# Weight sums of down tiles on VectorE, norm sums of first pairs on GpSimd, and other issue orders in an eight-core decoder step

## The chip, the cores and the metric

The kernel runs on the eight cores of one Trainium2 chip. Every core runs the same program on its own prompt sequence and its own share of the sample tokens; no core waits for another. The time is the device time of the slowest core in microseconds (us). Each core has TensorE (PE) for matmuls, VectorE (DVE), ScalarE (ACT) and GpSimd (POOL) for element-wise work, SyncE (SP) for issuing transfers, and 16 DMA engines. The two queues of transfers that matter here are SP's and GpSimd's: an engine issues its transfers in the order of its own instructions.

## The reference, cut to what matters

The network has two layers of width 1024. In each layer a SwiGLU FFN (hidden width 2816), a token mixer (layer 0: pooling and convolution, "even"; layer 1: a gated convolution of width 3, "odd"), a second FFN and a gated input embedding ("ple") are added to the residual `x`; a last norm gives the output.

```python
def swiglu(h, w_gate_up, w_down):
    gu = h @ w_gate_up
    gate, up = gu[..., :D_FF], gu[..., D_FF:]
    return (jax.nn.silu(gate) * up) @ w_down
...
def odd_mixer(h, sc_prefix, w_in, sc_weight, w_out):
    proj = h @ w_in
    gb, gc, xv = ...
    conv, new_sc = causal_depthwise_conv(gc * xv, sc_prefix, sc_weight)
    return (gb * conv) @ w_out, new_sc
...
    x = x + 0.5 * swiglu(rmsnorm(x, norm_ffn[i, 0]), w_ffn_gate_up[i, 0], w_ffn_down[i, 0])
    ...                                     # mixer on rmsnorm(x, norm_mix[i])
    x = x + 0.5 * swiglu(rmsnorm(x, norm_ffn[i, 1]), w_ffn_gate_up[i, 1], w_ffn_down[i, 1])
    gate = jax.nn.sigmoid(rmsnorm(x, norm_ple[i]) @ w_ple_gate[i])
    emb = rmsnorm(p[i].astype(x.dtype) @ w_ple_proj[i], norm_ple_proj[i])
    x = x + gate * emb
y = rmsnorm(x, norm_final)
```

## The kernel before

Tokens lie along the free dimension: per core four blocks of 512 prompt tokens (0 to 3) and one block of 128 sample tokens (`SB`). `x` stays on chip in f32; the normalised copies are `h` (bf16, for mixers and ple) and `hh` (f16, for the FFNs).

An FFN runs in two passes over pairs of blocks: the first over blocks 0 and 1 (p = 0), the second over 2 and 3 with the sample block (p = 1). A pass has two halves of the hidden rows, of 12 and 10 chunks. A half first takes one gate-up tile ("gu") per chunk and then four down tiles ("dn"). Both use a scheme that needs seven products for four quarters of a weight tile instead of eight, for which four sums of quarters are formed. For a down tile (class `Down`) the products are `p1` (quarter 0), `p5` (quarter 3, which the second sum overwrites), and then those with the sums 5, 1, 6 and 4 and quarter 2; each has 6 or 5 matmuls of 512 columns, accumulates in a PSUM bank and is added to `x` by one VectorE instruction (L584, `x<-ps,x`). The products of a tile share a bank, so the third may add to it only when the first has been read out.

Weights. In the first pass a tile is loaded raw, in f32 and cast to f16, by a transfer of GpSimd's queue (`ringh<-wts`), into a ring of 72 units of 256 columns, which holds some four or five tiles. `WStream.combine` (L707 ff) then forms the four sums on GpSimd (L580, `ringh<-ringh`, 512 wide for gate-up tiles, 768 or 640 for down tiles) and stores the seven quarters to memory (`wsum<-ringh`, SP's queue); the second pass loads them from there (`ringh<-wsum`, SP's queue) and needs no sum. Some tiles of the next FFN are summed ahead of their first pass ("presums", `presum` and `next_piece`, L729 ff): stage "norm" during second passes, with two buffers `stgn`, and stage "zone" in the odd mixer, with three buffers `stgz` of 256 columns; GpSimd's queue loads a piece, GpSimd sums it, SP's queue stores it. Which tiles come first is given by the list `EARLY` (L433). A presummed tile is loaded like one of a second pass.

Norms. Class `Norm` (L821) squares the chunks of a block on ScalarE, adds the squares (mode "dve" on VectorE, "pool" on GpSimd, L577 or L580 `scr<-scr,sq`; mode "pe" by TensorE with a matrix of ones), and after the inverse root writes the eight outputs (L584, `h<-x,par,scr` or `hh<-x,par,scr`) at a spacing `space`.

The order of each engine's instructions is written at build time: a planner walks through the program in TensorE's order and puts work that is deferred (`defer`, `at_time`) on its engine when its due time in planned TensorE time has come, or when something needs it (`ensure`). At run time an engine executes its list in that order and waits at semaphores. So a number such as `space` moves instructions and their waits, not times directly.

Mixers. `odd_mixer` (L1475) takes eight column tiles of the input projection for five blocks; `lead_order(8, 2)` says that every block first does two tiles and that the rest goes tile by tile over all blocks. For the sample block a tile loads a state (`scr<-st_sc`, SP's queue) and stores one (`o_sc_s`, SP's queue). In `ple` (L1531) each pair (`mo`, block) has ten matmuls and two VectorE instructions.

## Time and profile before

Runs: 2579.47, 2611.12 and 2758.97 us, median 2611.12. The profiled execution took 2588.32 us; its slowest core is core 2 with a span of 2586.8 us, the others have 2555.9 to 2579.1.

| engine | busy us | share of the span |
|---|---|---|
| PE | 2417.4 | 93% |
| DVE | 1787.9 | 69% |
| ACT | 995.6 | 38% |
| POOL | 906.1 | 35% |

| stage | from us | length | PE busy |
|---|---|---|---|
| layer 0 FFN 1, first pass, with the start | 0 | 283.5 | 233.9 |
| layer 0 FFN 1, second pass | 283.5 | 233.8 | 233.8 |
| even mixer | 517.3 | 196.1 | 191.9 |
| layer 0 FFN 2, first pass | 713.4 | 230.2 | 206.7 |
| layer 0 FFN 2, second pass | 943.6 | 240.6 | 238.4 |
| ple of layer 0 | 1184.2 | 100.1 | 88.7 |
| layer 1 FFN 1, first pass | 1284.3 | 225.6 | 208.9 |
| layer 1 FFN 1, second pass | 1509.9 | 233.6 | 233.6 |
| odd mixer | 1743.5 | 264.0 | 245.0 |
| layer 1 FFN 2, first pass | 2007.5 | 221.2 | 206.7 |
| layer 1 FFN 2, second pass | 2228.7 | 240.6 | 238.4 |
| ple of layer 1 | 2469.3 | 100.6 | 90.1 |
| end | 2569.9 | 16.9 | 1.3 |

The first table sums over the span; the second shows that TensorE's idle time is not spread evenly. A wait is put down to the event that released it; one for several events to the last of them.

### The profile page before, as it was taken

Reading aid. Unit: us, or ns where it says so; the run is one execution under the profiler, and the core shown is the slowest. Engines: PE = TensorE matmul, PEld = TensorE weight load, DVE = VectorE, ACT = ScalarE, POOL = GpSimd, SP = SyncE. Lnnn points to the kernel's source line nnn. Section 1 sums busy time; section 2 is a strip of 40 time slices with the busy share of each in tenths; the row PEclk is TensorE's granted clock in tenths of the full one; section 3 lists DMA queues with packets and bytes.
Section 4 is the critical chain, followed back from the end, with each engine's and each line's share of the span. In section 5 each row is a group of like instructions: output and inputs, shape, how many; then the busy total and the mean of one; then the engine's idle time right before and its main releaser. Section 6 shows DMA issues by size and latency. Waiting matters only on the chain.

```text
span 2586.8 us, 36160 instructions; the slowest of 8 cores (2555.9 to 2586.8 us)
## 1 busy us (share of the span) xinstructions
PE 2417.4 (93%) x13470; PEld 1155.1 (45%) x13470; DVE 1787.9 (69%) x2901; ACT 995.6 (38%) x1755; POOL 906.1 (35%) x899
## 2 busy tenths in 40 slices
PE   7788999999999889999898999998999989999996
PEld 3333455544444345544443345553444434455443
DVE  6859665766785676477884866576776767664877
ACT  3234433346651334244551342332333514432354
POOL 1567743112246844310035844311543143200000
PEclk9899999999999999999999999999999999999998
DMA  7697668535457877853047877753860465534413
GB/s 148 164 218 189 139 172 239 145 96 108 102 159 189 204 226 222 228 159 70 29 143 186 217 240 210 227 138 66 145 124 26 131 178 161 174 117 150 117 34 130
DMA packets 118161, 395.72 MB, mean 153 GB/s; under 512 B 13664, under 2 KB 57184, under 8 KB 109664
## 3 DMA queue, kind: packets, MB, share of 16 engines
q1 hardware_dynamic: 83664, 295.55, 34.3%
q0 software_dynamic: 33600, 96.74, 23.4%
q8 instruction: 106, 1.74, 0.3%
q10 hardware_dynamic: 720, 1.11, 0.1%
q14 instruction: 71, 0.58, 0.1%
HBM read 355.47 MB, written 124.39 MB: 186 GB/s over the span
## 4 chain that ended last, share of the span: by engine, by line
PE 63%; DVE 12%; DMA 10%; POOL 8%; issue 4%; ACT 2%; POOLq 0%; SPq 0%; ACTq 0%; DVEq 0%
PE ps L614 63%; DMA ringh<-wts 7%; POOL ringh L580 6%; DVE hh L584 2%; DVE x L584 2%; DVE h L584 2%; DVE scr L577 2%; DMA wsum<-stgz 1%; DVE scr L584 1%; DVE hih L577 1%; DMA wsum<-ringh 1%; ACT scr L571 1%; POOL stgz L580 1%; DMA scr<-st_sc 1%; ACT L569 1%
## 5 line engine op out<-in xcount | busy, mean ns | idle before, releaser
L571 ACT ACTIVATE scr<-ps 128x512 f32<-128x512 f32 (+1 forms) x814 | 436.9, 543 | 694.1 <-PE ps L614 675.7
L614 PE MATMUL ps<-hh,ringh 128*128 128x512 f16 (+1 forms) x3744 | 686.8, 335 | 6.4 <-DMA ringh<-wts 6.0
L614 PE MATMUL ps<-h,ring 128*128 128x512 bf16 (+1 forms) x2420 | 475.9, 353 | 29.1 <-DVE scr L584 9.8
L614 PE MATMUL ps<-ht,ringh 128*128 128x512 f16 x2016 | 475.1, 382 | 25.6 <-POOL ringh L580 11.9
L580 POOL TENSOR_TENSOR ringh<-ringh 128x512 f16<-128x512 f16 (+2 forms) x320 | 434.2, 1359 | 147.7 <-DMA ringh<-wts 111.0
L584 DVE SCALAR_TENSOR_TENSOR x<-ps,x 128x512 f32<-128x512 f32 (+1 forms) x512 | 319.6, 637 | 224.7 <-PE ps L614 223.9
L614 PEld LDWEIGHTS ps<-hh,ringh 128*128 128x128 f16 x3744 | 325.9, 98 | 325.8 <-DMA ringh<-wts 6.5
L577 DVE TENSOR_TENSOR scr<-ps,scr 128x512 f32<-128x512 f32 x525 | 354.5, 683 | 161.5 <-PE ps L614 150.7
L577 DVE TENSOR_TENSOR hih<-ps,scr 128x512 f16<-128x512 f32 x352 | 242.7, 690 | 182.2 <-PE ps L614 162.9
L614 PE MATMUL ps<-hih,ringh 128*128 128x512 f16 x1408 | 330.2, 381 | 27.0 <-DMA ringh<-wts 18.6
L614 PEld LDWEIGHTS ps<-h,ring 128*128 128x128 bf16 x2420 | 219.5, 99 | 271.1 <-issue 16.2
L614 PEld LDWEIGHTS ps<-ht,ringh 128*128 128x128 f16 x2016 | 195.1, 98 | 273.3 <-POOL ringh L580 17.8
L571 ACT ACTIVATE sq<-x 128x512 bf16<-128x512 f32 (+1 forms) x330 | 179.0, 556 | 301.8 <-DVE x L584 217.4
L614 PE MATMUL ps<-hit,ringh 128*128 128x512 f16 x1056 | 263.9, 396 | 20.3 <-POOL ringh L580 19.6
L580 POOL TENSOR_TENSOR hit<-hih,hih 128x512 f16<-128x512 f16 x77 | 90.3, 1174 | 541.8 <-DVE hih L577 488.3
L614 PEld LDWEIGHTS ps<-hih,ringh 128*128 128x128 f16 x1408 | 136.2, 98 | 191.5 <-DMA ringh<-wts 22.0
L571 ACT ACTIVATE scr<-scr 128x512 f32<-128x512 f32 x189 | 118.7, 628 | 239.6 <-DVE scr L577 239.5
L614 PEld LDWEIGHTS ps<-hit,ringh 128*128 128x128 f16 x1056 | 104.8, 101 | 157.0 <-POOL ringh L580 27.6
L580 POOL TENSOR_TENSOR stgn<-stgn 128x512 f16<-128x512 f16 x120 | 140.1, 1168 | 43.8 <-DMA stgn<-wts 35.5
L571 ACT ACTIVATE ps<-scr 128x512 f32<-128x512 f32 x168 | 101.0, 601 | 38.5 <-DVE scr L577 38.2
L577 DVE TENSOR_TENSOR hit<-hih,hit 128x512 f16<-128x512 f16 x176 | 102.1, 580 | 8.7
L640 POOL DMA_DIRECT2D ringh<-wts x88 | 49.2, 562 | 166.1 <-PE ps L614 148.1
(120 smaller groups left out, 1804.2 us busy)
## 6 DMA issues: line engine op xcount, KB each, us to landing
ringh<-wsum SPq DMA_DIRECT2D x120, 896.0 KB, 5.9
wsum<-ringh SPq DMA_DIRECT2D x40, 896.0 KB, 6.0
ringh<-wts POOLq DMA_DIRECT2D x56, 512.0 KB, 8.5
wsum<-stgn SPq DMA_DIRECT2D x30, 896.0 KB, 8.6
wsum<-ringh SPq DMA_DIRECT2D x16, 1344.0 KB, 7.5
ringh<-wsum SPq DMA_DIRECT2D x16, 1344.0 KB, 7.8
wsum<-ringh SPq DMA_DIRECT2D x16, 1120.0 KB, 6.3
ringh<-wsum SPq DMA_DIRECT2D x16, 1120.0 KB, 5.6
```

The source lines that it names most:

```text
L569: e.preload_act_table_set(tset)
L571: return e.activation(out=out, in_=in_, func=func, **kw)
L577: S.op("dve", lambda e: e.tensor_tensor(out=out, in0=in0, in1=in1, op=op), reads=[in0, in1], writes=[out])
L580: S.op("pool", lambda e: e.tensor_tensor(out=out, in0=in0, in1=in1, op=op), reads=[in0, in1], writes=[out])
L584: S.op("dve", lambda e: e.scalar_tensor_tensor(out=out, in0=in0, scalar=scalar, in1=in1, op0=op0, op1=op1), reads=rd, writes=[out])
L614: ins = e.matmul(o_, l, r, start=st, stop=sp, skip_group_check=cont)
L640: return S.op(eng, lambda e: e.dma_start(out=out, in_=in_), reads=[in_], writes=[out], dma_sem=sem, dma_total=total, extra_deps=extra)
```

## The change

1. `combine` forms the sums of down tiles on VectorE; those of gate-up tiles stay on GpSimd.
2. The norms at the end of an FFN's first pass (blocks 0 and 1) add their squares on GpSimd instead of VectorE.
3. The norm outputs of blocks 2 and 3 are spaced 2.2 and 3.5 of planned time instead of the default 0.7.
4. The odd mixer's order has every block do four tiles first instead of two.
5. Presums: stage "norm" has pace 12.5 and latency 11.0 instead of 15.0 and 13.0; a new stage "tail" with one buffer of 256 columns runs in the even mixer, with loads and stores on GpSimd's queue; the stores of stage "zone" move from SP's queue to GpSimd's.
6. `EARLY` lists gate-up tiles 0 to 6, then the even ones from 8 to 20, then 21, 19 and so on down to 7.
7. In `ple` the sample block alternates with block 2, and block 3 comes alone at the end.
8. The loads of `x` for blocks 2, 3 and `SB` in the first pass are due every 4.0 instead of 3.0, and their norms later.

The line numbers after L433 differ by one to three between the two kernels: L577, L580, L584, L598 and L640 before are L578, L581, L585, L599 and L641 of the change.

```diff
--- before.py
+++ after.py
@@ -34,7 +34,7 @@
 PAIRS = ((0, 1), (2, 3))
 RUNIT = 256
 NRUNIT = 72
-ZBYTES = 12288
+ZBYTES = 12544
 
 PCOL = {}
 _pc = 0
@@ -430,7 +430,7 @@
     H = [at(f"h{b}", [128, 8, BLK[b]], BF16, HAR[b], HB[b]) for b in range(NB)]
     H16 = [at(f"hh{b}", [128, 8, BLK[b]], F16, HAR[b], HB[b]) for b in range(NB)]
     HRAW = [H[2], H[3]]
-    EARLY = [("gu", m) for m in range(8)] + [("gu", m) for m in range(8, 22, 2)] + [("gu", m) for m in range(9, 22, 2)]
+    EARLY = [("gu", m) for m in list(range(7)) + list(range(8, 22, 2)) + list(range(21, 6, -2))]
     EARLY += [("dn", i, q) for q in range(2) for i in range(2)]
     HTS = alloc("hts", [128, 4, NSAMP], F16)
     hid0 = cur[0]
@@ -479,6 +479,7 @@
     PT.append(at("pt2", [128, 2, NSAMP], BF16, "zone", zo + 4096))
     STAGES = {
         "norm": [at(f"stgn{i}", [128, 7 * 512], F16, HAR[i], HB[i]) for i in range(2)],
+        "tail": [at("stgt", [128, 7 * 256], F16, "zone", zo + 4096)],
         "zone": [at(f"stgz{i}", [128, 7 * 256], F16, "zone", zone + i * 3584) for i in range(3)],
     }
     PAR = alloc("par", [128, NPAR], F32)
@@ -709,10 +710,11 @@
             n = wt_off[stored(k)][1]
             q = n // 4
             a = [t[:, j * q:(j + 1) * q] for j in range(7)]
-            pool_tt(a[4], a[0], a[3], ALU.subtract)
-            pool_tt(a[3], a[3], a[2], ALU.add)
-            pool_tt(a[5], a[3], a[0], ALU.subtract)
-            pool_tt(a[6], a[1], a[5], ALU.subtract)
+            tt = dve_tt if k[0] == "dn" else pool_tt
+            tt(a[4], a[0], a[3], ALU.subtract)
+            tt(a[3], a[3], a[2], ALU.add)
+            tt(a[5], a[3], a[0], ALU.subtract)
+            tt(a[6], a[1], a[5], ALU.subtract)
             if k[-1] == 0:
                 so = sum_off[stored(k)]
                 self.kept[stored(k)] = [dma("sp", d_ws[:, so:so + 7 * q], t[:, 0:7 * q], f"ssem{pl[0]}",
@@ -1170,7 +1172,7 @@
                 if (l, f) != (1, 1):
                     nl, nf = (l, 1) if f == 0 else (1, 0)
                     t0 = 0.0 if l or f else 50.0
-                    at_time(pe_t[0] + t0, lambda: W.presum("norm", nl, nf, 15.0, 13.0, 1.3, "sp", 165.0 - t0), ("next",))
+                    at_time(pe_t[0] + t0, lambda: W.presum("norm", nl, nf, 12.5, 11.0, 1.3, "sp", 165.0 - t0), ("next",))
             for pi, part in enumerate(HPARTS):
                 h = len(part) // 2
                 fin = pi == len(HPARTS) - 1
@@ -1187,7 +1189,7 @@
                         gu_sample(a, j, h)
                 nm = None
                 if fin:
-                    nm = {b: Norm(b, gnext, "pe" if p else "dve", None if p else 2.5, 0.0 if p else 195.0)
+                    nm = {b: Norm(b, gnext, "pe" if p else "pool", (2.2, 3.5)[b % 2] if p else 2.5, 0.0 if p else 195.0)
                           for b in PAIRS[p]}
                     nm[SB] = Norm(SB, gnext, "pe")
                 keys = [("dn", l, f, pi, q, p) for q in range(4)]
@@ -1250,6 +1252,7 @@
 
     def even_mixer(gnext):
         thold.add(0)
+        W.presum("tail", 0, 1, 15.0, 7.0, 0.9, "pool", 105.0)
         dve_memset(U[:, :, 0:30], 0.0)
         dve_memset(PTAIL[:, :, :], 0.0)
 
@@ -1474,11 +1477,11 @@
 
     def odd_mixer(gnext):
         thold.add(0)
-        at_time(pe_t[0] + 30.0, lambda: W.presum("zone", 1, 1, 5.0, 7.0, 0.9, "sp", 100.0), ("next",))
+        at_time(pe_t[0] + 30.0, lambda: W.presum("zone", 1, 1, 5.0, 7.0, 0.9, "pool", 100.0), ("next",))
         for t in XSCR:
             sfree(t)
         dve_memset(ZTAIL[:, :, :], 0.0)
-        order, last = lead_order(8, 2)
+        order, last = lead_order(8, 4)
         for oi, (c, b) in enumerate(order):
             n = BLK[b]
             ensure(("n", b))
@@ -1529,7 +1532,7 @@
     def ple(l, gnext):
         wp = kview(W.get(("plep", l)), 2)
         order = [(mo, b) for b in range(2) for mo in range(3)] + [(mo, b) for b in range(2) for mo in range(3, 8)]
-        order += [(mo, 2) for mo in range(8)] + [(mo, b) for mo in range(8) for b in (3, SB)]
+        order += [(mo, b) for mo in range(8) for b in (2, SB)] + [(mo, 3) for mo in range(8)]
         nm = {}
         for mo, b in order:
             n = BLK[b]
@@ -1552,7 +1555,7 @@
                     ALU.mult, ALU.add)
             sfree(th)
             nm[b].chunk(mo, 2.8)
-            if b == SB and mo == ch[-1]:
+            if b == 3 and mo == ch[-1]:
                 W.done(("pleg", l, ch))
         W.done(("plep", l))
         W.close()
@@ -1585,11 +1588,11 @@
     for c in range(8):
         at_time(33.0 + 0.8 * c, lambda c=c: raw[1].chunk(c), ("raw", 1))
     for i, (b, c) in enumerate((b, c) for b in range(2, NB) for c in range(8)):
-        at_time(75.0 + 3.0 * i, lambda b=b, c=c: load_x(b, c, (last_pe[0],)), ("x", b))
+        at_time(75.0 + 4.0 * i, lambda b=b, c=c: load_x(b, c, (last_pe[0],)), ("x", b))
     n0 = [Norm(b, "norm_ffn00", "pe", 2.0) for b in range(NB)]
     for b in range(2, NB):
         for mo in range(8):
-            at_time((105.0, 130.0, 155.0)[b - 2] + 2.0 * mo, lambda b=b, mo=mo: n0[b].chunk(mo, 0.0), ("n", b))
+            at_time((110.0, 142.0, 172.0)[b - 2] + 2.0 * mo, lambda b=b, mo=mo: n0[b].chunk(mo, 0.0), ("n", b))
     first = [(j, b) for b in range(2) for j in range(NRAW)]
     arrive = {(1, 0): 19.0, (2, 0): 22.5, (3, 0): 27.0, (4, 0): 30.5, (5, 0): 34.0, (6, 0): 37.5, (7, 0): 41.0, (0, 1): 44.5}
     for l in range(2):
```

Three places show how the instructions stand. In the rows a tile's name carries its buffer's number; `hih` and `hit` are the hidden rows and their sums, `x_43` and `x_44` the residual of blocks 0 and 1.

VectorE at the start of the down tiles in layer 0's second FFN, first pass, first half. Before:

```order
L584 SCALAR_TENSOR_TENSOR x_43<-ps,x_43 128x512
L577 TENSOR_TENSOR hih_59<-ps,scr_116 128x512
L577 TENSOR_TENSOR hit<-hih_59,hit 128x512
L584 SCALAR_TENSOR_TENSOR x_44<-ps,x_44 128x512
L584 SCALAR_TENSOR_TENSOR x_43<-ps,x_43 128x512
L584 SCALAR_TENSOR_TENSOR x_44<-ps,x_44 128x512 x2
L584 SCALAR_TENSOR_TENSOR x_43<-ps,x_43 128x512
L584 SCALAR_TENSOR_TENSOR x_44<-ps,x_44 128x512 x3
```

Of the change:

```order
L578 TENSOR_TENSOR ringh<-ringh 128x768 x4
L585 SCALAR_TENSOR_TENSOR x_43<-ps,x_43 128x512
L578 TENSOR_TENSOR hih_59<-ps,scr_118 128x512
L578 TENSOR_TENSOR hit<-hih_59,hit 128x512
L585 SCALAR_TENSOR_TENSOR x_44<-ps,x_44 128x512
L578 TENSOR_TENSOR ringh<-ringh 128x768 x4
L585 SCALAR_TENSOR_TENSOR x_43<-ps,x_43 128x512
L585 SCALAR_TENSOR_TENSOR x_44<-ps,x_44 128x512 x2
L585 SCALAR_TENSOR_TENSOR x_43<-ps,x_43 128x512
L585 SCALAR_TENSOR_TENSOR x_44<-ps,x_44 128x512 x3
L585 SCALAR_TENSOR_TENSOR x_43<-ps,x_43 128x512 x2
L585 SCALAR_TENSOR_TENSOR x_44<-ps,x_44 128x512 x2
```

Four times four sums now stand among the evacuations: the first before the first evacuation, the second two evacuations later; the third follows on the last row shown, and like the fourth, seven evacuations on, it stands where a tile's evacuations end and the next one's begin.

GpSimd around the same place. Before:

```order
L640 DMA ringh<-wts 128x2048
L580 TENSOR_TENSOR ringh<-ringh 128x512 x12
L640 DMA ringh<-wts 128x3072 x2
L580 TENSOR_TENSOR ringh<-ringh 128x768 x4
L640 DMA ringh<-wts 128x3072
L580 TENSOR_TENSOR ringh<-ringh 128x768 x4
L640 DMA ringh<-wts 128x3072
L580 TENSOR_TENSOR ringh<-ringh 128x768 x4
L640 DMA ringh<-wts 128x2048
L580 TENSOR_TENSOR ringh<-ringh 128x768 x4
L640 DMA ringh<-wts 128x2048 x2
L580 TENSOR_TENSOR ringh<-ringh 128x512 x4
```

Of the change:

```order
L581 TENSOR_TENSOR ringh<-ringh 128x512 x4
L581 TENSOR_TENSOR hit<-hih_60,hih_59 128x512
L641 DMA ringh<-wts 128x2048
L581 TENSOR_TENSOR ringh<-ringh 128x512 x8
L641 DMA ringh<-wts 128x3072 x4
L641 DMA ringh<-wts 128x2048 x2
L581 TENSOR_TENSOR ringh<-ringh 128x512 x4
L581 TENSOR_TENSOR hit<-hih_60,hih_59 128x512 x2
L641 DMA ringh<-wts 128x2048
L581 TENSOR_TENSOR ringh<-ringh 128x512 x4
L581 TENSOR_TENSOR hit<-hih_60,hih_59 128x512
L641 DMA ringh<-wts 128x2048
```

The sums of 768 are gone, and the four loads of 128x3072 stand one behind the other. In that whole pass GpSimd has 9 groups of four sums of 128x512 in place of 14; in layer 1's first FFN 9 in place of 11, in its second none, where also one of the eight down tiles is summed ahead. Over the program 31 down tiles are summed on VectorE.

VectorE in the odd mixer's first tiles, where the norm outputs of block 2 (`h_50`), block 3 (`h_51`) and the sample block (`h_52`) stand; `yc` rows end a mixer tile of a block. Before:

```order
L577 TENSOR_TENSOR yc_79<-scr_119,scr_120 128x512
L584 SCALAR_TENSOR_TENSOR h_52<-x_47,par,scr_116 128x128 x7
L584 SCALAR_TENSOR_TENSOR h_51<-x_46,par,scr_118 128x512
L584 SCALAR_TENSOR_TENSOR h_52<-x_47,par,scr_116 128x128
L584 SCALAR_TENSOR_TENSOR h_51<-x_46,par,scr_118 128x512 x4
L598 COPY xscr_85<-ztail 128x2
L577 TENSOR_TENSOR xscr_85<-ps,xscr_84 128x512
L598 COPY ztail<-xscr_85 128x2
L584 SCALAR_TENSOR_TENSOR xscr_86<-xscr_85,par,xscr_86 128x512 x2
L577 TENSOR_TENSOR yc_79<-xscr_86,xscr_87 128x512
L584 SCALAR_TENSOR_TENSOR h_51<-x_46,par,scr_118 128x512
L584 SCALAR_TENSOR_TENSOR h_50<-x_45,par,scr_122 128x512
```

Of the change:

```order
L578 TENSOR_TENSOR yc_79<-scr_120,scr_122 128x512
L585 SCALAR_TENSOR_TENSOR h_52<-x_47,par,scr_123 128x128 x7
L585 SCALAR_TENSOR_TENSOR h_51<-x_46,par,scr_117 128x512
L585 SCALAR_TENSOR_TENSOR h_52<-x_47,par,scr_123 128x128
L599 COPY xscr_85<-ztail 128x2
L578 TENSOR_TENSOR xscr_85<-ps,xscr_84 128x512
L599 COPY ztail<-xscr_85 128x2
L585 SCALAR_TENSOR_TENSOR xscr_86<-xscr_85,par,xscr_86 128x512 x2
L578 TENSOR_TENSOR yc_79<-xscr_86,xscr_87 128x512
L585 SCALAR_TENSOR_TENSOR h_51<-x_46,par,scr_117 128x512
L585 SCALAR_TENSOR_TENSOR h_50<-x_45,par,scr_121 128x512 x2
L585 SCALAR_TENSOR_TENSOR h_51<-x_46,par,scr_117 128x512
```

The outputs of blocks 2 and 3 are no longer in one piece: between the first and the last of block 3 five mixer tiles pass now, and one did before. In the same stage SP's queue before has 20 stores `wsum<-stgz` among 16 state transfers, for instance

```order
L640 DMA wsum<-stgz_100 128x7x256
L640 DMA wsum<-stgz_101 128x7x256
L640 DMA wsum<-stgz_99 128x7x256
L640 DMA wsum<-stgz_100 128x7x256
L640 DMA xscr_87<-st_sc 128x32
L640 DMA o_sc_s<-xscr_87 128x32
L640 DMA wsum<-stgz_101 128x7x256
L640 DMA wsum<-stgz_99 128x7x256
```

and with the change the state transfers alone:

```order
L641 DMA xscr_84<-st_sc 128x32
L641 DMA o_sc_s<-xscr_84 128x32
L641 DMA xscr_88<-st_sc 128x32
L641 DMA o_sc_s<-xscr_88 128x32
L641 DMA scr_118<-st_sc 128x32
L641 DMA o_sc_s<-scr_118 128x32
```

The stores stand on GpSimd's queue now, each ahead of the next sums.

## Rows read from the trace of the kernel before

**Rows 1.** The page, first lines, whole span: busy time, share, instructions.

```profile
PE 2417.4 (93%) x13470; PEld 1155.1 (45%) x13470; DVE 1787.9 (69%) x2901; ACT 995.6 (38%) x1755; POOL 906.1 (35%) x899
```

**Rows 2.** Stages: window, length, PE, PEld, DVE, ACT, POOL busy, PEclk, DMA, GB/s.

```profile
0.00:283.50 283.50, 233.91 (x999) 98.94 (x1000) 207.89 (x312) 94.97 (x157) 143.90 (x129) 0.95 0.77 179
283.50:517.30 233.80, 233.80 (x1480) 122.35 (x1481) 149.97 (x260) 86.14 (x159) 99.17 (x104) 1.00 0.66 174
...
713.40:943.60 230.20, 206.69 (x934) 90.17 (x932) 164.59 (x234) 78.56 (x132) 141.33 (x122) 0.99 0.71 185
...
1743.50:2007.50 264.00, 245.01 (x1298) 116.49 (x1296) 182.65 (x310) 86.13 (x166) 104.36 (x126) 0.97 0.47 92
```

**Rows 3.** Waits of TensorE, whole span: total us, times, longest.

```profile
PE ps L614 <- DMA ringh<-wts: 38.5, 10, 12.8
PE ps L614 <- POOL ringh L580: 31.6, 20, 4.8
PE ps L614 <- DVE scr L584: 17.7, 8, 4.4
...
PE ps L614 <- DVE x L584: 8.9, 6, 2.8
```

**Rows 4.** Waits of TensorE, layer 0's second FFN, first pass.

```profile
PE ps L614 <- POOL ringh L580: 17.6, 8, 4.8
```

**Rows 5.** Waits of TensorE, the first stage.

```profile
PE ps L614 <- DMA ringh<-wts: 26.3, 5, 12.8
PE ps L614 <- POOL ringh L580: 4.5, 4, 1.7
```

**Rows 6.** Instructions by form, whole span: busy us, mean ns, idle before.

```profile
L580 POOL TENSOR_TENSOR ringh<-ringh 128x768 f16<-128x768 f16 x64 | 105.1, 1642 | 47.1 <-DMA ringh<-wts 39.5 <-POOL ringh L580 1.1
...
L580 POOL TENSOR_TENSOR ringh<-ringh 128x640 f16<-128x640 f16 x64 | 98.1, 1533 | 63.6 <-DMA ringh<-wts 56.3 <-POOL ringh L580 1.2
...
L580 POOL TENSOR_TENSOR stgz<-stgz 128x256 f16<-128x256 f16 x80 | 62.0, 776 | 22.9 <-DMA stgz<-wts 14.7
...
L580 POOL TENSOR_TENSOR scr<-scr,sq 128x512 f32<-128x512 f32 x36 | 43.1, 1197 | 98.4 <-ACT sq L571 95.5 <-POOL scr L580 1.6 <-ACT h L571 0.6
...
L577 DVE TENSOR_TENSOR scr<-scr,sq 128x512 f32<-128x512 f32 x48 | 41.5, 872 | 0.0
```

**Rows 7.** Timeline, down tiles of layer 0's second FFN: start, us, engine.

```profile
796.32 4.43 PE L614 MATMUL ps<-hit,ringh 128*128 128x512 f16 x12 [4.75 <-POOL ringh L580]
...
807.27 0.69 DVE L584 SCALAR_TENSOR_TENSOR x<-ps,x 128x512 f32<-128x512 f32 x1 [0.60 <-PE ps L614]
```

**Rows 8.** Sums of hidden rows on VectorE, whole span: ns min/median/max.

```profile
L577 DVE TENSOR_TENSOR hit<-hih,hit x176: 410/425/2298, 89.9 to 2426.1; 128x512 f16<-128x512 f16 x176
L577 DVE TENSOR_TENSOR hih<-hih x88: 411/419/1858, 90.3 to 2424.3; 128x512 f16<-128x512 f16 x88
```

**Rows 9.** The same by form, layer 0's second FFN, first pass.

```profile
L577 DVE TENSOR_TENSOR hit<-hih,hit 128x512 f16<-128x512 f16 x22 | 17.9, 813 | 0.9
L577 DVE TENSOR_TENSOR hih<-hih 128x512 f16<-128x512 f16 x11 | 14.6, 1323 | 0.0
```

**Rows 10.** Waits of all engines, odd mixer: total us, times, longest.

```profile
ACT scr L571 <- DMA scr<-st_sc: 36.8, 4, 11.8
...
PE ps L614 <- ACT xscr L571: 7.4, 2, 4.1
...
PE ps L614 <- DVE h L584: 6.7, 1, 6.7
...
PE ps L614 <- ACT scr L571: 3.4, 2, 3.0
```

**Rows 11.** Timeline of VectorE, odd mixer.

```profile
1750.90 7.93 DVE L584 SCALAR_TENSOR_TENSOR h<-x,par,scr 128x128 bf16<-128x128 f32 x13
```

**Rows 12.** Timeline of SP's queue, odd mixer.

```profile
1802.09 22.93 SPq L640 DMA_DIRECT2D wsum<-stgz  x4
```

**Rows 13.** The chain that ended last, its end: start, us, engine.

```profile
2574.31 1.93 DVE x L584 x7
```

## The prediction

> **What bounds the kernel now.** I read the page's first part, then the busy table by stages, then the waits of TensorE, first of the whole span and then stage by stage, and last the rows of single instructions where a wait sits. TensorE is busy for 2417.4 us of a span of 2586.8 [rows 1], so at its present work no more than 169 us can be won, and the reader should ask of every part of the change which piece of those 169 it touches. The table says where they lie [rows 2]: the passes over blocks 2 and 3 have none (233.80 busy of 233.80), while the first passes lose 23.5 us in layer 0's second FFN (206.69 of 230.20) and the odd mixer 19.0 (245.01 of 264.00). The waits name who was late [rows 3]: loads of raw weights 38.5 us, weight sums on GpSimd 31.6, VectorE in L584 for `scr` 17.7 (the ple stages), then smaller ones. In layer 0's second FFN the sums take 17.6 of the loss [rows 4]; of the load waits 26.3 lie in the first pass of all, where nothing can be summed in advance [rows 5].
>
> **The change part by part.** Durations are those of the profiled execution, so the sum stands against its 2588.3 us. The three runs are 2579.5, 2611.1 and 2759.0; the lower two have a mean of 2595.3, 7 us above the profiled one. I add these 7 at the end.
>
> *Sums of the down tiles to VectorE.* GpSimd loses all sums 640 wide and 60 of the 64 that are 768 wide (one tile is now summed in advance): 98.1 + 60 x 1.642 = 197 us of its 906 [rows 1, 6]. The wait at 796.32 in layer 0's second FFN is such a place: TensorE stands 4.75 us for a sum [rows 7]. The order shows a second relief, nine raw gate-up tiles instead of fourteen there. Of 31.6 us I take back 26: all but the 4.5 of the first pass and one more. Ends: nothing and -31.6.
>
> What it costs: the sums stand on VectorE's queue right behind the last evacuation of the tile before and in front of the first evacuation of their own. The tile's second product (`p5`) reads the quarter that the second of the four sums writes. A product takes 1.30 us of TensorE (0.69 of evacuation and 0.60 of idling, [rows 7]); so `p5` can begin 0.69 + 2c behind the previous evacuation's start, where TensorE would want it after 1.30: a stall of 2c - 0.61 per tile, c being one sum. The trace has no sum of this width on VectorE. The nearest rows are the 512-wide sums there, 0.411 at the least [rows 8], which scaled by width gives 0.62 for 768; with part of it fixed I take 0.55. That is 0.49 x 31 tiles = 15 us. From c = 1.2 or so the evacuation of `p1` (0.69 + 4c + 0.69) is late for the product that adds to the same bank too, which adds 2c - 1.91. Ends: 0 (sums issued before they are wanted) and 45 (c = 1.0).
>
> Here a row speaks against me: the same 512-wide sums took up to 1.858 us, and the sum `hit<-hih,hit` had a mean of 0.813 in layer 0's second FFN [rows 8, 9], against a minimum of 0.410, while GpSimd was working. The Trainium skill, page "SBUF — State Buffer", section "Who interferes with whom", says that a VectorE instruction with two SBUF inputs contends with a GpSimd instruction that reads SBUF, and that the one that comes second waits for the whole of the other. The stretched rows agree with that. By that rule the sums would stretch wherever GpSimd works beside them. I hold against it that GpSimd's 197 us leave, so much of what VectorE collided with is gone; the rule's case, held to the full, is the second rival: +73 in place of -41.
>
> *Loads behind the sums.* GpSimd's queue issues the raw loads, and now passes no sum of a down tile before the next issue. But a load is issued when the ring frees, and then takes its time; I take -3 of the 12.2 us outside the first pass. Ends: 0 and -12.
>
> *Norm sums of first pairs to GpSimd.* 56 adds leave VectorE, at up to 0.872 some 12 us for each of four passes, and cost GpSimd 1.197 each, 17 us per pass, in room that the down sums' 50 us left [rows 6]. Of TensorE's 8.9 us for `x` on VectorE [rows 3] I take -3. One load issue now stands behind an add that waits for a square of ScalarE: +2. Ends of the two together: -9 and +8.
>
> *Odd mixer.* TensorE waits once for `h`, 6.7 us [rows 10], behind 13 norm outputs in a row, which held VectorE for 7.93 us [rows 11]. With four tiles ahead on every block and the far blocks' outputs 2.2 and 3.5 apart, the order shows them between the mixer's own instructions. I take -6. The stores of summed pieces leave SP's queue: it stood 22.93 us on four of them, ahead of a state load [rows 12], and ScalarE waited 36.8 us in four times for such loads [rows 10]. TensorE's waits for ScalarE there, 7.4 in `xscr` and 3.4 in `scr`, follow from that; I take -9 of 10.8. What is late next is GpSimd, which now holds store, landing and next load of a side; a piece costs it 4 x 0.776 us [rows 6] and nobody here waits for the pieces. Together -15. Ends: +5 (a weight load behind a store that has not landed) and -18.
>
> *Ple order.* VectorE bounds these stages where two kinds of block alternate, and TensorE waits 17.7 us for it [rows 3]. With the sample block put beside block 2 and block 3 alone at the end, the work is the same and its lumps are other ones: -6, ends +6 and -17. In the tail the sample's seven outputs (1.93 us, [rows 13]) come before the last block's: -2.
>
> *The tail stage in the even mixer.* Eight pieces on GpSimd, 4 x 0.776 us each [rows 6], beside a mixer that loses little. With one buffer, the next load waits until the store has landed, and GpSimd's queue with it, ring loads too: +3, ends 0 and +12. *Loads and norms of x* at 4.0 instead of 3.0: -2, ends -8 and +8.
>
> *Clock.* The mean granted clock was 0.95 of the upper level (2.4 GHz) in the first stage and 0.97 in the odd mixer [rows 2]. One point of it on the odd mixer's 245 us is 2.5 us. Fewer pauses give back some: -4, ends 0 and -10.
>
> Sum: -26 + 15 - 3 - 3 + 2 - 15 - 6 - 2 + 3 - 2 - 4 = **-41**, so 2547 in a profiled execution and **2554** as the runs stand.
>
> **The rivals.**
>
> 1. *VectorE takes GpSimd's place as the late one.* For it: VectorE is the second busiest engine at 69% [rows 1], and every sum stands in front of evacuations. If each sum takes 0.39 more (0.813 less 0.425, the mean in the disturbed stretch and the median, [rows 8, 9]), c is 0.94, the stall 1.27 and the price 39 us instead of 15; GpSimd, held up in turn, gives back only half of the 26. That is -41 + 24 + 13 = -4: 2584, and no change. Against it: GpSimd is much freer. Chance 0.22.
>
> 2. *The sums collide for good: slower.* The sums of the down tiles on VectorE meet gate-up sums, pieces and norm adds on GpSimd. The in-place sum `hih<-hih` had a mean of 1.323 in layer 0's second FFN, 0.91 above its undisturbed 0.411 [rows 8, 9]; with 0.91 on every sum c is 1.46, the stall 2 x 1.46 - 0.61 + 2 x 1.46 - 1.91 = 3.3 us and the price 103 us. The waits for GpSimd stay, for it is blocked too; the other terms are -30. That gives +73: 2661. It decides for slower than 2% (+52) where 31 x (4c - 2.52) passes 82, from c = 1.29. Against it: that mean was taken beside a GpSimd that was adding without pause. Chance 0.08.
>
> 3. *The load waits go with the sums.* For it: ring loads are issued by the engine that did the sums. If all 12.2 us outside the first pass go and 13 of the 26.3 within it, that is 22 more: 2525. Against it: a load is issued only when its ring place is free, which no edit changes. Chance 0.20.
>
> That the change does not move what it says is excluded by the order.
>
> **How the numbers follow.** My forecast has 0.50. The two per cent that a measurement of this kernel can tell from no change are 52 us: faster means below 2536 in the profiled execution. The forecast's centre lies 11 us short of that and its terms are uncertain by some 40, so 0.22 of its 0.50 is faster; with rival 3 that makes 0.42. Within 2% are the other 0.28 and rival 1: 0.50. Slower is rival 2: 0.08. The predicted time is the forecast's, 2554. The low end takes rival 3 (2532 with the 7) and most of the gain ends of the odd mixer and of ple below it, 2505; the high end is rival 1 (2591 with the 7) and half of the tail stage's and the x loads' upper ends, 2605. Rival 2 stays out.
>
> **What would show it.** Right: in the table of layer 0's second FFN, GpSimd's busy time falls by about 50 us and the first passes' idle time shrinks; no wait of TensorE for sums on GpSimd over 2 us outside the first pass; VectorE's ring sums of 768 near 0.55 us with waits of TensorE for them near 15 us in all; no wait for `h` over 1 us in the odd mixer, and no load of sample state over 5 us late. Wrong: ring sums on VectorE with a mean over 0.9 us; TensorE's waits on VectorE's sums above 40 us; a new wait for weights in either mixer; or load waits that fall far below 35 us.

## The result and the profile after

The change is faster by 0.6%: the ratio to the kernel before is 0.994, with a 95% interval of 0.992 to 0.996; the profiled execution took 2573.85 us. In some executions the cores of one die, sometimes of both, show a lower granted clock and take some per cent longer (2901.36 us is one of the change); the ratios here are formed without those. The forecast was a change of -41 us, to 2554; 0.6% is -16 us. So the direction was right and the size two to three times too large.

The page's first lines after (core 6, the slowest), answering to [rows 1]:

```profile
PE 2404.5 (93%) x13470; PEld 1152.2 (45%) x13470; DVE 1798.0 (70%) x2969; ACT 999.8 (39%) x1757; POOL 823.7 (32%) x885
```

GpSimd lost 82 us and VectorE gained 10, with little effect on TensorE's share. The stages tell more. This table gives the length of each, from the last matmul of one to that of the next, as the median over the eight cores of a profiled execution; the second ple stage is taken to the end of the program (the expectations below count it without that tail). "Sums alone" is the experiment with that one edit, and the last column is the version that the experiments led to.

| stage | before | after | difference | sums alone | best |
|---|---|---|---|---|---|
| layer 0 FFN 1, first pass, with the start | 279.6 | 274.5 | -5.1 | 272.4 | 273.4 |
| even mixer | 196.4 | 218.3 | **+21.9** | 196.3 | 196.2 |
| layer 0 FFN 2, first pass | 228.0 | 216.0 | -12.0 | 221.2 | 221.8 |
| ple of layer 0 | 99.9 | 96.6 | -3.3 | 100.0 | 96.7 |
| layer 1 FFN 1, first pass | 224.5 | 212.3 | -12.2 | 218.5 | 213.0 |
| odd mixer | 257.8 | 262.9 | **+5.1** | 259.6 | 249.5 |
| layer 1 FFN 2, first pass | 211.9 | 212.3 | +0.4 | 210.6 | 210.7 |
| ple of layer 1, to the end | 115.4 | 112.9 | -2.5 | 114.6 | 112.9 |
| the four second passes | 952.7 | 955.0 | +2.3 | 950.9 | 954.0 |

The first passes gave back 29 us, the mixers took 27. In the busy table (columns as in [rows 2]) the even mixer of before, and of core 6 of the change the even mixer, layer 0's second FFN's first pass and the odd mixer read:

```profile
517.30:713.40 196.10, 191.86 (x1511) 92.71 (x1510) 127.62 (x235) 115.64 (x196) 38.74 (x56) 1.00 0.45 105
```

```profile
511.20:732.40 221.20, 198.93 (x1514) 94.56 (x1512) 132.54 (x233) 115.73 (x195) 81.10 (x104) 0.95 0.54 118
732.40:949.60 217.20, 205.03 (x930) 90.19 (x928) 164.50 (x255) 78.06 (x131) 76.80 (x76) 0.98 0.71 186
...
1738.90:2002.30 263.40, 243.45 (x1299) 116.07 (x1298) 194.56 (x310) 85.87 (x166) 130.51 (x153) 0.97 0.46 95
```

In the even mixer TensorE is busy for 198.9 of 221.2 us at a mean clock of 0.95 of the upper level; before it was 191.9 of 196.1 at 1.00. Some 18 us of the loss are pauses, 7 are matmuls that took longer at the lower clock.

TensorE's waits over the whole span, answering to [rows 3]:

```profile
PE ps L615 <- DMA ringh<-wts: 20.6, 9, 12.6
PE ps L615 <- ACT scr L572: 19.8, 12, 10.7
PE ps L615 <- DVE ringh L578: 18.3, 12, 3.8
PE ps L615 <- ACT sq L572: 18.2, 15, 3.9
PE ps L615 <- DVE x L585: 16.0, 14, 2.8
PE ps L615 <- DVE scr L585: 10.9, 12, 2.2
...
PE ps L615 <- DVE x L578: 8.2, 4, 7.1
PE ps L615 <- ACT xscr L572: 7.8, 4, 5.2
PE ps L615 <- POOL ringh L581: 6.4, 5, 1.8
PE ps L615 <- DVE u L585: 5.5, 2, 4.3
PE ps L615 <- DMA rr<-u: 5.5, 2, 5.0
```

The sums on GpSimd went from 31.6 to 6.4, the loads from 38.5 to 20.6. In their place stand the sums on VectorE (18.3); in the even mixer `x` in L578 (8.2, where L577 of before had 1.1) and two waits that before did not have, `u` and `rr<-u`; and ScalarE's `scr` (19.8 for 10.8), 10.7 of it in one wait in the odd mixer.

The ring sums on VectorE by form, and the sums of hidden rows, answering to [rows 6, 8]:

```profile
L578 DVE TENSOR_TENSOR ringh<-ringh 128x640 f16<-128x640 f16 x64 | 43.4, 677 | 2.9 <-DMA ringh<-wts 1.2
L578 DVE TENSOR_TENSOR ringh<-ringh 128x768 f16<-128x768 f16 x60 | 33.4, 556 | 7.0 <-DMA ringh<-wts 5.5
...
L578 DVE TENSOR_TENSOR hih<-hih x88: 410/418/1376, 91.3 to 2412.5; 128x512 f16<-128x512 f16 x88
```

At 768 columns a sum took 0.556 us where the prediction took 0.55. At 640, where the norm adds of GpSimd run beside them, it took 0.677, more than the wider one; the experiment with those adds back on VectorE has 0.490.

**Where the even mixer's time went.** Timelines of GpSimd, VectorE and TensorE (columns as in [rows 7]):

```profile
524.36 4.21 POOL L581 TENSOR_TENSOR stgt<-stgt 128x256 f16<-128x256 f16 x4 [12.93 <-DMA stgt<-wts]
529.41 0.98 POOL L641 DMA_DIRECT2D wsum<-stgt  x1 [0.84 <-POOL stgt L581]
535.25 0.78 POOL L641 DMA_DIRECT2D stgt<-wts  x1 [4.86 <-DMA wsum<-stgt]
536.02 0.21 POOL L602 COPY scr<-ptail 128x16 f32<-128x16 f32 x1
...
536.27 0.69 DVE L578 TENSOR_TENSOR h<-scr 128x512 bf16<-128x512 f32 x1 [6.49 <-POOL scr L602]
...
549.54 1.04 PE L615 MATMUL ps<-h,ring 128*128 128x512 bf16 x2 [4.33 <-DVE u L585]
```

GpSimd stands 12.93 us until a piece has come, sums it and issues its store, then stands another 4.86 us until that has landed, because the next load wants the same buffer. Behind all this in its order are the mixer's copies of 16 columns (`ptail`). VectorE needs the first and idles 6.49 us; its backlog reaches TensorE 13 us later. The waits of all engines in the mixer show the sum of it, and that GpSimd waited as long for pieces to come as for stores to land:

```profile
POOL stgt L581 <- DMA stgt<-wts: 36.5, 6, 12.9
POOL stgt L641 <- DMA wsum<-stgt: 33.5, 7, 9.2
...
DVE h L578 <- POOL scr L602: 30.2, 4, 11.9
```

In the mixer of before VectorE waited 1.6 us for these copies:

```profile
DVE h L577 <- POOL ptail L601: 1.6, 2, 1.4
```

**Where the odd mixer's time went.** The wait for `h` of 6.7 us [rows 10] is gone, and this took its place: ScalarE and TensorE at the four sample tiles that now follow one another.

```profile
1847.80 0.40 ACT L572 ACTIVATE scr<-xscr,par 128x128 f32<-128x128 f32 x1 [12.74 <-DMA xscr<-st_sc]
...
1848.42 23.93 PE L615 MATMUL ps<-h,ring 128*128 128x512 bf16 x120 [10.68 <-ACT scr L572]
```

The state load had been issued at 1834.64, right behind the state store of the sample tile before it, on a queue that held only state transfers, and landed 13.1 us later:

```profile
1834.25 0.34 SPq L641 DMA_DIRECT2D o_sc_s<-xscr  x1
1834.64 0.47 SPq L641 DMA_DIRECT2D xscr<-st_sc  x1
```

The kernel before had one such load, too. The first of the four waits that make up ScalarE's 36.8 us [rows 10] is for a load that was issued before the 22.93 us of stores [rows 12] and had no store of a piece right in front of it; the other three loads (waits of 11.75, 3.13 and 10.37 us) did come behind such stores.

```profile
1798.72 0.53 SPq L640 DMA_DIRECT2D scr<-st_sc  x1
...
1810.63 0.40 ACT L571 ACTIVATE scr<-scr,par 128x128 f32<-128x128 f32 x1 [11.50 <-DMA scr<-st_sc]
```

On this core of the change the eight state loads took 3.3, 13.1, 12.0, 8.7, 2.7, 3.7, 1.8 and 1.6 us to land. While each of the three late ones was under way, GpSimd's queue moved 1.8 to 2.3 MB; beside each of the others it moved at most 0.7 MB. In before the late one stood beside 2.3 MB. That goes together; no run shows that it is the cause.

### The profile page after: what moved, and what is told of

The parts are those of the page before. It is cut to its first block, busy times and chain, and to the rows that moved or that the text cites. A ratio compares the mean times of both kernels' runs of the same rounds, so it can differ in the third digit from the quotient of the medians.

```text
span 2572.1 us, 36197 instructions; the slowest of 8 cores (2548.0 to 2572.1 us)
## 1 busy us (share of the span) xinstructions
PE 2404.5 (93%) x13470; PEld 1152.2 (45%) x13470; DVE 1798.0 (70%) x2969; ACT 999.8 (39%) x1757; POOL 823.7 (32%) x885
## 4 chain that ended last, share of the span: by engine, by line
PE 66%; DVE 18%; DMA 7%; issue 4%; ACT 3%; POOL 2%; SPq 0%; ACTq 0%; DVEq 0%; POOLq 0%
PE ps L615 66%; DMA ringh<-wts 3%; DVE x L585 3%; DVE h L585 2%; DVE hh L585 2%; DVE ringh L578 2%; DVE scr L585 2%; DVE scr L578 2%; POOL ringh L581 1%; DVE hih L578 1%; DMA wsum<-ringh 1%; DMA stgt<-wts 1%; ACT L570 1%; ACT scr L572 1%; DVE ht L578 1%
## 5 line engine op out<-in xcount | busy, mean ns | idle before, releaser
L578 DVE TENSOR_TENSOR scr<-ps,scr 128x512 f32<-128x512 f32 x524 | 357.4, 687 | 172.0 <-PE ps L615 160.3
L585 DVE SCALAR_TENSOR_TENSOR x<-ps,x 128x512 f32<-128x512 f32 (+1 forms) x512 | 319.0, 638 | 188.3 <-PE ps L615 187.2
L578 DVE TENSOR_TENSOR hih<-ps,scr 128x512 f16<-128x512 f32 x352 | 243.0, 690 | 169.9 <-PE ps L615 154.3
L615 PE MATMUL ps<-hih,ringh 128*128 128x512 f16 x1408 | 328.4, 380 | 13.1 <-DVE x L585 9.1
L615 PE MATMUL ps<-hit,ringh 128*128 128x512 f16 x1056 | 258.0, 388 | 25.4 <-DVE ringh L578 18.3
L581 POOL TENSOR_TENSOR hit<-hih,hih 128x512 f16<-128x512 f16 x77 | 90.4, 1175 | 459.9 <-DVE hih L578 377.2
L581 POOL TENSOR_TENSOR ringh<-ringh 128x512 f16<-128x512 f16 x160 | 196.1, 1228 | 28.8 <-DMA ringh<-wts 10.8
L581 POOL TENSOR_TENSOR stgn<-stgn 128x512 f16<-128x512 f16 x140 | 163.3, 1167 | 93.8 <-DMA stgn<-wts 83.7
L581 POOL TENSOR_TENSOR scr<-scr,sq 128x512 f32<-128x512 f32 x84 | 98.7, 1181 | 172.1 <-ACT sq L572 166.6
L641 POOL DMA_DIRECT2D ringh<-wts x79 | 43.9, 558 | 335.7 <-PE ps L615 263.2
```

The costliest lines, as they stand in the source:

```text
L578: S.op("dve", lambda e: e.tensor_tensor(out=out, in0=in0, in1=in1, op=op), reads=[in0, in1], writes=[out])
L581: S.op("pool", lambda e: e.tensor_tensor(out=out, in0=in0, in1=in1, op=op), reads=[in0, in1], writes=[out])
L585: S.op("dve", lambda e: e.scalar_tensor_tensor(out=out, in0=in0, scalar=scalar, in1=in1, op0=op0, op1=op1), reads=rd, writes=[out])
L615: ins = e.matmul(o_, l, r, start=st, stop=sp, skip_group_check=cont)
L641: return S.op(eng, lambda e: e.dma_start(out=out, in_=in_), reads=[in_], writes=[out], dma_sem=sem, dma_total=total, extra_deps=extra)
```

## The experiments

Each run shares its runs of the kernel before; ratios are to those. Stage lengths are again medians over the cores, as in the table above.

**Without the even mixer's presum stage**

```
-        W.presum("tail", 0, 1, 15.0, 7.0, 0.9, "pool", 105.0)
```

> The change without the presum stage in the even mixer. Theory A (GpSimd's queue, which waits for the landing of each piece's store in its one buffer, holds up the copies that VectorE and then TensorE need): the even mixer falls from some 218 us to within 2 of the 196 of before, its waits of TensorE from some 20 us to under 4; layer 0's second FFN has four more raw tiles in its first pass and grows by 2 to 6 us; in all 14 to 20 us less than the change, a ratio to before near 0.987. Rival B (the spaced norm outputs of blocks 2 and 3 delay VectorE there): the mixer stays above 212 us and the total within 5 us of the change.

Even mixer 196.6 us instead of 218.3, layer 0's second FFN's first pass 221.4 instead of 216.0; the median core's span 2543.3 instead of 2558.6. There is no ratio: one execution alone of this run, the profiled one of 2554.59 us, can be compared.

```profile
517.60:714.20 196.60, 190.45 (x1495) 92.80 (x1512) 127.18 (x233) 115.91 (x196) 37.62 (x56) 1.00 0.45 103
```

The clock is back at 1.00. The stage cost 21.7 us and was worth 5.4. Theory A's numbers hold, B falls.

**The same stage at half the pace**

```
-        W.presum("tail", 0, 1, 15.0, 7.0, 0.9, "pool", 105.0)
+        W.presum("tail", 0, 1, 27.0, 14.0, 0.9, "pool", 105.0)
```

> The change with the even mixer's presum stage at a pace of 27 and a latency of 14 instead of 15 and 7: four pieces (two tiles) instead of eight, whose loads stand behind the mixer's copies on GpSimd's queue instead of in front of them. Theory A (the wait for the landing of a store, with the copies behind it): the even mixer falls from some 218 to 196 to 202 us. Rival J (GpSimd's work on the pieces itself): half the pieces cost half, some 207 us. Layer 0's second FFN's first pass lies between 216 and 221 us.

Even mixer 203.5, the FFN's pass 221.8; ratio 0.992 (0.989 to 0.996). With half the pieces a third of the cost is left: 1.5 us above A's band and 3.5 below J's number. In the trace the second load is issued behind the first block's copies instead of in front of them, and so are the sums of the second and the third piece, which wait for their loads, behind those of a block; the third load still stands in front of a block's copies. VectorE waits for copies once, behind the first piece, and TensorE's longest waits are those for `rr<-u`:

```profile
DVE h L578 <- POOL scr L602: 8.3, 1, 8.3
PE ps L615 <- DMA rr<-u: 4.5, 2, 2.3
```

So the place in GpSimd's order counts (A), but the run changed the number of pieces with it and does not part A from J.

These few pieces also bought nothing in the FFN that follows.

**Two tiles ahead in the odd mixer**

```
-        order, last = lead_order(8, 4)
+        order, last = lead_order(8, 2)
```

> The change with two instead of four tiles ahead in the odd mixer. Theory C (four sample tiles in a row put four state loads and five ring loads at one moment; the state loads land late): the wait of 8 to 11 us on ScalarE at the sample tiles goes or halves, the odd mixer falls from some 262 us to 253 to 257, the total by 5 to 9 us. Rival D (the stores of pieces on GpSimd's queue are what makes state loads and ring loads late): the mixer stays at 260 us or more and the wait of ScalarE for state loads stays above 8 us.

Odd mixer 264.8, ratio 0.994 (0.988 to 1.001). TensorE's long wait on ScalarE shrank to 3.9 us, as C had it, but the mixer did not gain, since another wait came. That it stays above 260 us, and that ScalarE itself still waits 12.4 us for a state load, are D's two signs, though not for D's reason:

```profile
PE ps L615 <- DVE h L585: 16.3, 2, 11.9
PE ps L615 <- ACT scr L572: 3.9, 1, 3.9
```

With outputs of block 3 spaced 3.5 apart, two tiles ahead are too few: `h` is late by 16 us where it was 6.7 before. Spacing and lead belong together.

**Without presum stage and with two tiles ahead**

The edits of the first and the third experiment together.

> The change without the even mixer's presum stage and with two tiles ahead in the odd mixer. Theories A and C: the gains of the two add up, 19 to 29 us less than the change, a ratio to before near 0.984. If either falls, the total shows only the other.

Even mixer 196.1, odd mixer 268.0; ratio 0.988 (0.978 to 0.997). Only the first gain shows.

**Stores of the odd mixer's pieces back on SP's queue**

```
-        ... W.presum("zone", 1, 1, 5.0, 7.0, 0.9, "pool", 100.0) ...
+        ... W.presum("zone", 1, 1, 5.0, 7.0, 0.9, "sp", 100.0) ...
```

> The change with the stores of the odd mixer's pieces on SP's queue, as before. Theory C: state loads then stand behind stores again, so the mixer keeps its 262 us or grows by up to 8 us. Rival D: the mixer falls by 5 us or more, and the wait of 8 to 11 us goes.

Odd mixer 259.5, 3.4 less; ratio 0.992 (0.987 to 0.997). Neither: the wait on ScalarE stays, 12.9 us at its longest, so the stores on GpSimd's queue did not make it (D falls). Nor did the move help the state loads, which was half of this term in the prediction: with the stores back, three of them stand behind 21, 17 and 13 us of stores, ScalarE waits 2.9 us at most for them on the slowest core, and TensorE waits less in `xscr` than with the change (2.8 us in all, for 7.8). With four tiles ahead, stores in front of these loads cost TensorE nothing that its waits show.

**The default spacing of norm outputs**

```
-    ... (2.2, 3.5)[b % 2] if p else 2.5 ...
+    ... None if p else 2.5 ...
```

> The change with the default spacing of norm outputs for blocks 2 and 3. Theory G (with four tiles ahead nobody needs these outputs early, and spread among the odd mixer's own instructions they only delay its chain): the odd mixer falls from some 262 to 256 to 260 us, no wait for h comes back (under 1 us). Rival H (the spacing is what took the wait for h away): a wait for h of 4 to 7 us returns and the mixer stays at 262 us or more.

Odd mixer 266.0, even mixer 223.4, ple 99.7 and, to the end, 115.7; ratio 1.003 (1.000 to 1.007). No wait for `h` comes back, so H falls; but G falls as well, for the mixer is 3 us longer. TensorE waits in the odd mixer

```profile
PE ps L615 <- ACT scr L572: 21.3, 3, 13.7
```

and the timeline of VectorE has

```profile
1779.46 12.03 DVE L585 SCALAR_TENSOR_TENSOR h<-x,par,scr 128x512 bf16<-128x512 f32 x11
```

Eleven outputs in a row hold VectorE for 12 us, and the mixer's own tiles stand behind them. Ple is back at its old length (99.9 and 115.4), too.

**The sample states loaded ahead**

```
+    STS = at("sts", [128, 8, 2 * NS], F32, "zone", zone + 3 * 3584)
...
+        dma("sp", STS[:, :, :], d_stsc[:, :, :], "stsc0")
...
-                dma("sp", ze[:, 0:P], d_stsc[:, c, :], f"stsc{c}")
+                dve_copy(ze[:, 0:P], STS[:, c, :])
```

> The change with all sample states of the odd mixer loaded by one transfer at its start into a place of their own, from which VectorE copies 32 columns per tile; the eight small loads go. Theory I (each state load is issued only when its buffer is free and lands 9 to 14 us later, and four sample tiles in a row wait for two of them): TensorE's wait of 8 to 11 us on ScalarE goes to under 2, the odd mixer falls from some 262 to 251 to 255 us. Rival D (it is GpSimd's queue and its ring loads): the wait stays, the mixer at 260 us or more.

Odd mixer 249.3, 13.6 less and below I's band; ratio 0.990 (0.986 to 0.994). TensorE's waits there:

```profile
PE ps L616 <- ACT xscr L573: 6.3, 3, 3.0
PE ps L616 <- ACT sq L573: 1.4, 3, 0.6
PE ps L616 <- ACT scr L573: 1.1, 1, 1.1
```

The wait that theory I named is gone, and D's forecast fails. But the run takes the loads away, so it does not tell why they landed late. Against before the mixer is 8.5 us shorter, of which the wait for `h` is 6.7; TensorE's waits for ScalarE in `xscr` and `scr`, 7 us as the mean of eight cores, are as long as they were then. What the state loads had cost before is therefore not shown.

**Only the sums of down tiles on VectorE, in the kernel before**

```
+            tt = dve_tt if k[0] == "dn" else pool_tt
-            pool_tt(a[4], a[0], a[3], ALU.subtract)
+            tt(a[4], a[0], a[3], ALU.subtract)
...
```

> The kernel before with only the sums of down tiles on VectorE. Theory E (the swap takes 25 us of waits for GpSimd away and gives back 18 in waits for the sums on VectorE and some 7 in late evacuations): the first passes of the four FFNs together fall by 0 to 8 us, and the total is within 8 us of before. Rival F (the swap itself is worth the 11 us net that the prediction gave it and more, and the other edits ate it): the first passes fall by 15 us or more.

Ratio 0.990 (0.987 to 0.993): faster than the whole change (0.994; median core's span 2544.7 against 2558.6). The first passes fell by 21 us together (table above), as rival F had it; theory E falls. TensorE's waits of the slowest core:

```profile
PE ps L614 <- DMA ringh<-wts: 26.1, 12, 12.5
...
PE ps L614 <- DVE ringh L577: 15.3, 13, 3.9
...
PE ps L614 <- DVE x L584: 11.1, 14, 2.8
...
PE ps L614 <- POOL ringh L580: 10.1, 10, 3.9
```

As the mean of the eight cores, waits for GpSimd's sums fell by 19.8 us and for raw loads by 8.8, and 14.8 came for sums on VectorE and 3.4 for `x`: 10.4 net. The rest of the 21 us is not waiting. I had left it out: with fewer and shorter pauses went a higher clock, and the same matmuls took less time. Layer 1's first FFN's first pass, on core 2 of before and on this run's slowest core:

```profile
1284.30:1509.90 225.60, 208.90 (x928) 90.48 (x929) 164.87 (x240) 82.50 (x138) 127.28 (x107) 0.96 0.69 184
1273.00:1493.80 220.80, 205.76 (x926) 89.17 (x925) 170.18 (x272) 81.73 (x136) 75.37 (x75) 0.98 0.71 191
```

Over the four first passes TensorE's busy time fell by 10 us as the mean of eight cores, and by 5 without cores 6 and 7, which had the lowest clocks in before's execution (0.973 and 0.970): a quarter to a half of the 21 us.

**The sums back on GpSimd, in the change**

```
-            tt = dve_tt if k[0] == "dn" else pool_tt
+            tt = pool_tt
```

> The change with the sums of down tiles back on GpSimd. Theory K (the swap is worth its 21 us in the first passes whatever the number of presummed tiles, for the waits lie at the down tiles): the first passes together grow by 15 to 22 us, TensorE's waits for sums on GpSimd come back at 20 us or more. Rival L (with fewer raw gate-up tiles GpSimd has the time for all its sums): they grow by less than 8 us, and the waits for GpSimd stay under 12.

Ratio 1.006 (1.001 to 1.010). The first passes grew by 20 us; the waits are

```profile
PE ps L615 <- DMA ringh<-wts: 32.1, 12, 12.6
PE ps L615 <- POOL ringh L581: 30.0, 21, 4.6
```

on its slowest core. As the mean of eight cores the waits for loads grew by 11 us, those for GpSimd's sums by 17. Theory K holds: presums do not replace the swap, and the load waits move with it.

**The norm sums of first pairs back on VectorE**

```
-    ... "pe" if p else "pool" ...
+    ... "pe" if p else "dve" ...
```

> The change with the norm sums of first pairs back on VectorE. Theory M (these adds lie beside other work on either engine): each first pass stays within 2 us. Rival N (on VectorE they stand between evacuations and ring sums): each first pass grows by 2 to 4 us and TensorE's waits for x on VectorE grow by 4 us or more in all. Rival O (on GpSimd they hold up ring loads or the norm): the first passes fall by 2 us or more each.

First passes within 1.6 us of the change, ratio 0.986 (0.978 to 0.994) from three executions, its median core 0.6 us from the change's. Theory M: no gain or loss of this edit can be told from these runs. But it shows what the adds on GpSimd do to the sums beside them, for without them the 640-wide sums on VectorE are back at

```profile
L578 DVE TENSOR_TENSOR ringh<-ringh 128x640 f16<-128x640 f16 x64 | 31.4, 490 | 1.7
```

and TensorE's waits for VectorE's sums on the slowest core at 15.1 us instead of 18.3.

**The ple order of before**

The two lines of the order and the release of the gate weights as before.

> The change with the ple order of before. Theory P (the 3.3 us that the first ple stage gained come from the spaced norm outputs, not from the order of blocks): ple stays at 96 to 97 us in both layers. Rival Q (the order brings it): the first ple stage returns to 99 to 101 us, the second to 97 or more.

Ple 97.3 and, to the end, 112.9, against 96.6 and 112.9; ratio 0.996 (0.991 to 1.000). Theory P, with a blemish: the first stage is 0.3 above its band. The order is worth 0.7 us at the most; the rest of the gain of both stages is the spacing's, as the experiment on it shows (99.7 and 115.7).

**The version that this leads to**

The change without the even mixer's presum stage and with the states loaded ahead.

> The change without the even mixer's presum stage and with the odd mixer's sample states loaded ahead in one transfer. Theories A and I: the two gains add up, even mixer 196 to 198 us, odd mixer 248 to 251, layer 0's second FFN's first pass some 221, the median core's span 28 to 32 us below the change's, a ratio to before of 0.983 to 0.986. If they share a cause, it stays above 0.988.

Ratio 0.979 (0.974 to 0.985), somewhat below what was expected; the profiled execution 2537.82 us. Even mixer, second FFN and odd mixer of its slowest core:

```profile
511.30:707.40 196.10, 192.01 (x1513) 92.85 (x1512) 127.29 (x233) 115.68 (x195) 37.75 (x56) 1.00 0.44 103
707.40:931.30 223.90, 206.16 (x931) 90.03 (x929) 164.30 (x255) 78.40 (x130) 97.25 (x96) 0.98 0.73 191
1719.70:1968.10 248.40, 240.56 (x1300) 115.63 (x1298) 199.49 (x318) 86.31 (x166) 133.67 (x153) 0.99 0.48 100
```

The two gains add up: the median core's span is 2530.1, 28.5 below the change's.

## Why the prediction was wrong

**The steps that failed are the two mixers.** The forecast had -12 us for the two together and they took +27, 39 us off. The first passes made up for part of that: -29 us, where the terms that touch them sum to -17. So the total missed by less than its parts did.

*The tail stage, +3 with ends 0 and +12:* measured +21.7 in the mixer, less 5.4 in the FFN behind it. The prediction named half of the mechanism (one buffer, the queue stands until the store has landed, 33.5 us in all) and not the other (GpSimd also stands until the piece has come, 36.5 us), and then asked only for ring loads behind it. The mixer's small copies stand in the same order, and VectorE waited 30.2 us for them on the slowest core. In the trace of before they are rows of 0.2 us: an instruction's length says nothing of who waits for it.

*The odd mixer, -15 with ends +5 and -18:* measured +5.1. The first half was right: the wait for `h` went, 6.7 to nothing. The second half was wrong. I read the stores in front of a state load as the cause of all of ScalarE's 36.8 us; 11.50 of it was for a load with no store of a piece in front. With the stores gone three loads of eight still took 8.7 to 13.1 us to land. With four tiles ahead four sample tiles follow one another, each load stands behind the state store of the tile before, and nothing hides it: TensorE waited 10.68 us at once, where the longest such wait before was 4.1 [rows 10]. The experiment with states loaded ahead gives -13.6 against the change, but against before -8.5 of the -15 that I had hoped for.

**The main steps held.** GpSimd's sums: -25.2 on the slowest core for -26. The sums on VectorE: 18.3 us of waits for 15, the sum itself 0.556 us for 0.55; with the later evacuations (waits for `x`, from 8.9 to 16.0) the cost is some 25, within the ends. That the waits come so near 15 is in part luck: it was to be 0.49 us at each of 31 tiles, and it was 12 waits of 1.5 us on average, 3.8 at the longest. Contention did not decide. In the one place where it shows, the half with norm adds on GpSimd, a sum took 0.677 us (0.490 with those adds back on VectorE), far from the 1.29 of the second rival. That is the answer of these runs to the rule of the Trainium skill, page "SBUF — State Buffer", section "Who interferes with whom": the trace agrees in kind, for the sums stretched when GpSimd's adds came beside them, by 0.187 us on the mean, and the size is small here.

**Terms that were too small.** Load waits: -18 on the slowest core and -14 as the mean of eight, for -3. So rival 3 was right in its mechanism. The waits fell when the sums left GpSimd (-9 with that edit alone) and came back with them (+11), although a load still needs a free ring place. The clock: 5 to 10 of the 21 us that the sums' move brought alone are matmul time, where I had -4 for the whole change.

**Terms with the wrong owner.** Ple gained 5.8 us with the tail, for -8 of the two terms, but by the spacing of norm outputs. The norm sums of first pairs brought -1 at the most for -3. Layer 1's first FFN has 218.5 with the sums alone and 212.3 with the change; that this is the denser presums, which I had folded into the first term, is likely but no run has them alone. Nor does one have the loads of `x` alone.

Two sums of the prediction do not come out. By its own formula the evacuation of `p1` is late from c = 0.96, not 1.2; at the measured 0.556 and 0.677 neither matters. And the low end of the range, 2505, is not reached by the ends it names: they take 14 us from 2532, which is 2518.

Rival 1 did not come about: VectorE's sums cost TensorE 18.3 us of waits and not 39, and GpSimd gave back 25.2 and not half of 26. Rival 2 did not either. The forecast's size failed in stages where it had put small or favourable numbers without asking who stands behind the waiting instruction.

What stays open: how much of the mixers' remaining waits for `rr<-u` with few presum pieces is GpSimd's queue and how much the transfers themselves; and whether state loads land late because of the loads of GpSimd's queue beside them, with which they go together here. With the state loads gone the question no longer costs this kernel anything.

## What to carry to other kernels

When an edit makes an engine wait for a transfer, list every instruction behind it on that queue and who reads its result, the shortest ones first: copies of 0.2 us cost 22 us here. A bundle of edits hides its parts; the one edit alone, run on the kernel before, was worth more than the bundle. And a wait that is moved from one engine to another can still pay twice, by what was queued behind it and by the clock.

## What the runs showed of the hardware

A transfer of 128 rows of 128 bytes (one tile's sample states) took between 1.6 and 13.1 us to land on the change's slowest core, the three slow ones of eight (8.7 to 13.1) longer than a weight tile of 512 KB (`ringh<-wts`, median 7.7 us); those three had 1.8 to 2.3 MB of GpSimd's queue beside them. A ring sum of 768 columns took VectorE 0.556 us, a third of GpSimd's 1.642; one of 640 columns took 0.490, and 0.677 with GpSimd's norm adds beside it. In the even mixer 18 us of further pauses went with a mean clock of 0.95 instead of 1.00 of the upper level (2.4 GHz), and with 7 us more of matmul time.
